# Modulation products moved to TensorE column groups, and a short convolution spread over three engines

### What does this kernel compute?

```python
for l in range(2):
    mod = silu(c) @ w_ada[l] + b_ada[l]                     # 1024 x 6144
    sh_mix, sc_mix, gt_mix, sh_mlp, sc_mlp, gt_mlp = split(mod, 6)
    h = rms_norm(x, g_pre_mix[l]) * (1 + sc_mix) + sh_mix
    x_m, z, glu_a, glu_b = split(h @ w_in[l], 4)            # 1024 x 4096
    x_c = silu(causal_depthwise_conv(x_m, w_conv_m[l], b_conv_m[l]))   # 4 taps
    q, k = per_head(x_c, w_q[l]), per_head(x_c, w_k[l]);  v = per_head(x_m, w_v[l])
    a = causal_depthwise_conv(glu_a * sigmoid(glu_b), w_dw[l], b_dw[l])  # 31 taps
    ...                                                     # mLSTM over q, k, v; norms; gates
    x = x + gt_mix * rms_norm(concat(h_m, a) @ w_out[l], g_post_mix[l])
    h = rms_norm(x, g_pre_mlp[l]) * (1 + sc_mlp) + sh_mlp
    x = x + gt_mlp * rms_norm(square(relu(h @ w_ff1[l])) @ w_ff2[l], g_post_mlp[l])
sh, sc, gt = split(silu(c_2) @ w_mod + b_mod, 3)            # 1024 x 3072
sh_c, sc_c, _ = split(silu(c_ctx) @ w_mod + b_mod, 3)       # the same for the context rows
...                                                         # the second block
```

### What was edited?

All modulation blocks now go to TensorE. The four 128-row slices of a block are four products of 32 columns of the conditioning vector by 128 x 512 weights, each in its own 32 partitions of one bank; two blocks accumulate. ScalarE copies the bank out, and four small products with a selection matrix add the four partition groups and turn them into columns; VectorE adds the bias. These steps stand at fixed places in every matrix stage (products after the first tile of a block, columns after the last). The plan of the weights changes: in the first mixer the blocks of `w_ada` stand two to each matrix stage up to the last z stage, and none stands in the output stage or is left for the MLP. In the short convolution, the first tap is a scaled copy on ScalarE from the bank, and the low part of xc is a subtraction on GpSimd.

```diff
-            gemm_blocks(f"glu_a{l}{half}", w_in, 0, DT, GLU_A + 512 * half, 1, some(2 - 2 * half, rest))
+            gemm_blocks(f"glu_a{l}{half}", w_in, 0, DT, GLU_A + 512 * half, 1, some(2, rest))
...
-            gemm_blocks(f"x_m{l}{half}", w_in, 0, DT, X_M + 512 * half, 1)
-            gemm_blocks(f"z{l}{half}", w_in, 0, DT, Z + 512 * half, 1)
+            gemm_blocks(f"x_m{l}{half}", w_in, 0, DT, X_M + 512 * half, 1, some(2, rest))
+            gemm_blocks(f"z{l}{half}", w_in, 0, DT, Z + 512 * half, 1, some(2, rest))
...
-        gemm_blocks(f"w_out{l}", A["w_out"][l], 0, 2 * DT, 0, 2, some(6, rest), 2, 1)
+        gemm_blocks(f"w_out{l}", A["w_out"][l], 0, 2 * DT, 0, 2, first=2)
...
+            def gemv_products():
+                for name, g, kh, p in gemv.take():
+                    bank = ("gemv", name, g)
+                    ps = banks.of[bank] if kh else banks.take(bank, gemv.drained(name, g))
+                    c0 = 8 if name == "mod2" else 0
...
+                    for n in range(2):
+                        s = (p + n) % RAW
+                        for k in range(2):
+                            j = 2 * n + k
+                            m = pe.e.matmul(ps[32 * j:32 * j + 32, :], cact[:, c0 + 4 * kh + j:c0 + 4 * kh + j + 32],
+                                            raw[s][:, 512 * k:512 * k + 512], start=kh == 0, stop=kh == 1)
+                        m.then_inc(raw_free[s], 1)
...
+            def gemv_columns():
+                for name, g in gemv_rows.take():
...
+                    pe.wait_ge(*row_copied.at(name, g))
+                    for n in range(4):
+                        m = pe.e.matmul(banks.of[bank][:, w * n:w * n + w], gemv_row[g % 2][:, n * P:(n + 1) * P],
+                                        gemv_sel[:, 0:w], start=True, stop=True)
...
+                        if m == 0:
+                            gemv_products()
+                        elif m == 3:
+                            gemv_columns()
...
+            def gemv_copy():
+                for name, g, p in gemv.take():
+                    act.wait_ge(raw_free[p % RAW], p // RAW + 1)
...
+                    act.e.activation(gemv_row[g % 2][:, :], banks.of["gemv", name, g][:, :], ACT.Copy).then_inc(
+                        row_copied.mark(name, g), 1)
...
+                    w = p[:, W_CONV_M + 8 * (CONV_M - 1) + n:W_CONV_M + 8 * (CONV_M - 1) + n + 1]
+                    act.e.activation(acc4[j][:, :], ps[:, :], ACT.Copy, scale=w).then_inc(conv4_first.mark(l, n), 1)
...
-                            m = dve.e.tensor_scalar(acc, wk, ck, None, ALU.mult)
-                        else:
-                            m = dve.e.scalar_tensor_tensor(acc, wk, ck, acc, ALU.mult, ALU.add)
...
-                        if back == 0:
-                            m = dve.e.tensor_scalar(acc, xf, w, None, ALU.mult)
...
-                        dve.wait_ge(*xc_hi_ready.at(l, n))
-                        dve.e.tensor_tensor(lo[:, :], acc4[n % 4][:, :], hi[:, :].bitcast(F32), ALU.subtract).then_inc(
-                            xc_ready.mark(l, n), 1)
...
+                        pool.wait_ge(*xc_hi_ready.at(l, n))
+                        pool.e.tensor_tensor(lo[:, :], acc4[n % 4][:, :], hi[:, :].bitcast(F32), ALU.subtract).then_inc(
+                            xc_ready.mark(l, n), 1)
```

More of the change, by code:

```diff
@@ L102, in weight_plan, with gemm_blocks @@
     plan = []
-    def gemm_blocks(key, w, row0, kt, col0, groups, between=(), first=0, skip=0):
+    def gemm_blocks(key, w, row0, kt, col0, groups, between=(), first=0):
         between = deque(between)
         for g in range(groups):
-            per_block = 0 if g < skip else 1 if not skip else 2
             for kh in range(kt // 4):
@@ L110, in gemm_blocks @@
                 plan.append(block((key, g, kh), w[row:row + 512, col0 + g * 512:col0 + g * 512 + 512], True))
-                for _ in range(min(per_block, len(between))):
+                if between:
                     plan.append(between.popleft())
@@ L118, in gemv_blocks @@
                 for g in range(g0, g1) for kh in range(2)]
-    for pair in (0, 2):
-        even, odd = (gemv_blocks("ada0", A["w_ada"][0], g, g + 1) for g in (pair, pair + 1))
-        plan += [b for both in zip(even, odd) for b in both]
+    plan += gemv_blocks("ada0", A["w_ada"][0], 0, 4)
     for l in range(DEPTH):
@@ L260, in build @@
         s_2, s_2c, g_2o = column(8), column(8), column(8)
-        cact = column(24)
+        cact = column(56)
         stage = at("param_rows", 90, [P, 9, P])
         x_tok = at("x_tok", 80, [P, N_CH, D])
-        gemv_acc = at("gemv_acc", 102, [P, 512])
-        gemv_part = [at(f"gemv_part{i}", 100, [P, 512], BF16, part=256 * i) for i in range(3)]
-        gemv_row = [at(f"gemv_row{i}", 98 + i, [1, T]) for i in range(2)]
+        gemv_row = [at(f"gemv_row{i}", 101 + i, [P, T]) for i in range(2)]
         y = [at(f"y{i}", 84 + i, [P, T]) for i in range(DT)]
@@ L483, in build, with __init__, drained, take @@
         class Gemv:
[L486 to L490, removed]
+            targets = {"ada0": [(mod[0], 48)], "ada1": [(mod[1], 48)], "mod2": [(mod2, 24), (mod2c, 16)]}
+            def __init__(self):
+                self.waiting = []
             def goals(self, name, g):
[L493 to L534, removed]
+                return [dst for dst, n in self.targets[name] if 4 * g < n]
+            def drained(self, name, g):
+                return mod_ready, (name, len(self.goals(name, g)) - 1, g)
+            def take(self):
+                while self.waiting:
+                    yield self.waiting.pop(0)
         class Taps:
@@ L550, in x_at @@
             return (x_even, x_odd)[n % 2].at(n) if c == "in" else x_new.at(c, n)
-        def matrix_row(g):
-            return g in (1, 3)
         order = mixer_order()
         def tensor_program():
[L559 to L571, removed]
-            def feed_piece(key, n, piece, is_split, p):
[L574 to L601, removed]
@@ new lines, in tensor_program @@
+            gemv, gemv_rows = Gemv(), Gemv()
+            def gemv_products():
[3 more added lines that the diff above has]
+                    c0 = 8 if name == "mod2" else 0
+                    pe.wait_ge(*cact_ready.at())
+                    pe.wait_ge(*consts.at("cact_pad"))
+                    for n in range(2):
+                        pe.wait_ge(*w_landed[(p + n) % RAW].at(p + n))
+                    for n in range(2):
+                        s = (p + n) % RAW
[4 more added lines that the diff above has]
+                        m.then_inc(raw_free[s], 1)
+                    if kh:
+                        gemv_rows.waiting.append((name, g))
@@ L603, in tensor_program @@
+            def feed_piece(key, n, piece, is_split, p):
+                if not is_split and n == 0:
+                    gemv.waiting.append((*key, p))
             feed = Feed(feed_piece)
@@ L1059, in tensor_program @@
             mean_square("mix0")
-            feed.first(8)
+            for n in range(8):
+                feed.first(n + 1)
+                gemv_products()
+                gemv_columns()
             feed.prefetch()
@@ L1090, in feed_piece @@
                     act.e.activation(w_hi[t][:, place], raw[s][:, 0:size], ACT.Copy).then_inc(w_hi_ready.mark(p), 1)
[L1091 to L1095, removed]
+                elif key[2] == 1 and n == 1:
+                    gemv.waiting.append((*key[:2], p))
+            gemv, copied = Gemv(), []
+            def gemv_copy():
+                for name, g, p in gemv.take():
+                    act.wait_ge(raw_free[p % RAW], p // RAW + 1)
+                    if len(copied) >= 2:
+                        act.wait_ge(*full.at("gemv", *copied[-2]))
+                    copied.append((name, g))
+                    act.e.activation(gemv_row[g % 2][:, :], banks.of["gemv", name, g][:, :], ACT.Copy).then_inc(
+                        row_copied.mark(name, g), 1)
             feed = Feed(feed_piece)
@@ L1600, in scalar_program @@
             mean_square("mix0")
-            feed.first(8)
+            for n in range(8):
+                feed.first(n + 1)
+                gemv_copy()
             feed.prefetch()
@@ L1617, in vector_program @@
         def vector_program():
-            cut_no = [0]
-            def gemv_sum(name, a):
-                return gemv_acc[:, :] if name == "ada0" else banks.of["sums", name, a][:, :]
-            def cut(name, a, g, dst):
-                acc = gemv_sum(name, a)
-                if cut_no[0]:
-                    dve.wait_ge(*full.at("gemv", *cuts_done[-1]))
-                cut_no[0] += 1
-                cuts_done.append((name, a, g))
-                for n in range(3):
-                    dve.wait_ge(*gemv_step.latest())
-                    dve.e.tensor_copy(gemv_part[n][:, :], acc).then_inc(
-                        gemv_step.mark(name, a, g, "cut" if n == 2 else ("part", n)), 1)
-                    if n < 2:
```

(92 more changed lines are left out.)

59 lines of the change are left out of this document (19 added, 40 removed).

### Where does the old version spend its time?

How to read it: one execution, slowest core, us unless ns; L and a number is a source line. 1 busy time by engine, 2 the same in 40 slices (tenths; PEclk the granted TensorE clock), 3 DMA queues, 4 the chain that set the end, 5 groups by cost and what they waited for, 6 DMA issues and landing times.

```text
span 2708.1 us, 28532 instructions
## 1 busy us (share of the span) xinstructions
PE 2370.8 (88%) x10893; PEld 1844.6 (68%) x10893; DVE 1358.8 (50%) x2320; ACT 985.5 (36%) x1607; POOL 1095.2 (40%) x596
## 2 busy tenths in 40 slices
PE   5988768879999899958888898996997888999997
PEld 2767536657888677744666777784787666888886
DVE  4899963676556339995316543314221473203322
ACT  2325545333323333536534232324222464422223
POOL 1436623534444435652353243453341331444443
PEclk8999989989999999978998999997999898999998
DMA  6522201635565232220132343332211111233331
GB/s 209 189 90 86 67 8 31 202 104 176 188 192 189 85 110 82 78 74 0 32 109 94 111 133 125 114 102 93 63 53 53 42 46 34 94 125 102 91 104 47
DMA packets 157976, 265.71 MB, mean 98 GB/s; under 512 B 27792, under 2 KB 35472, under 8 KB 157840
## 3 DMA queue, kind: packets, MB, share of 16 engines
q1 hardware_dynamic: 149488, 249.53, 29.5%
q10 hardware_dynamic: 8352, 14.35, 1.6%
HBM read 255.46 MB, written 8.39 MB: 97 GB/s over the span
## 4 chain that ended last, share of the span: by engine, by line
PE 69%; DVE 19%; ACT 5%; POOL 2%; issue 2%; DMA 2%; SPq 0%; DVEq 0%; ACTq 0%
PE bank L613 20%; PE bank L614 20%; PE bank L615 20%; DVE bank L1842 7%; DVE acc L1872 2%; DVE gemv_acc L1679 1%; POOL w_lo L2232 1%; DMA w_raw<-in_w_ada 1%; DVE y L1746 1%; PE bank L720 1%; PE bank L909 1%; DVE acc L1869 1%; PE bank L739 1%; DVE x_all L1740 1%; PE bank L895 1%
## 5 line engine op out<-in xcount | busy, mean ns | idle before, releaser
L2232 POOL TENSOR_TENSOR w_lo<-w_raw,w_hi 128x1024 fp32r<-128x1024 f32 x344 | 819.7, 2405 | 1050.5 <-ACT w_hi L1090 1049.9
L613 PE MATMUL bank<-h_hi,w_lo 128*128 128x512 f32 x1728 | 701.7, 406 | 102.6 <-POOL w_lo L2232 48.1
L614 PE MATMUL bank<-h_lo,w_hi 128*128 128x512 f32 x1728 | 687.5, 398 | 0.0
L615 PE MATMUL bank<-h_hi,w_hi 128*128 128x512 f32 x1728 | 686.5, 397 | 0.0
L1090 ACT ACTIVATE w_hi<-w_raw 128x1024 fp32r<-128x1024 f32 x344 | 343.8, 1041 | 879.4 <-PE bank L615 666.3
L613 PEld LDWEIGHTS bank<-h_hi,w_lo 128*128 128x128 f32 x1728 | 333.2, 193 | 199.2 <-issue 112.4
L615 PEld LDWEIGHTS bank<-h_hi,w_hi 128*128 128x128 f32 x1728 | 333.2, 193 | 72.2
L614 PEld LDWEIGHTS bank<-h_lo,w_hi 128*128 128x128 f32 x1728 | 333.9, 193 | 69.1 <-issue 3.1
L1842 DVE SCALAR_TENSOR_TENSOR bank<-a_pad,params,bank 128x512 f32<-128x512 f32 x406 | 276.5, 748 | 2.1
L613 PE MATMUL bank<-f_hi,w_lo 128*128 128x512 f32 x512 | 203.3, 397 | 4.3 <-DVE f_lo L1960 1.9
L615 PE MATMUL bank<-f_hi,w_hi 128*128 128x512 f32 x512 | 201.7, 394 | 0.0
(11 more groups left out here) (296 smaller groups left out, 3400.4 us busy)
## 6 DMA issues: line engine op xcount, KB each, us to landing
w_raw<-in_w_in SPq DMA_DIRECT2D x144, 512.0 KB, 3.7
w_raw<-in_w_ff SPq DMA_DIRECT2D x128, 512.0 KB, 4.1
w_raw<-in_w_ada SPq DMA_DIRECT2D x96, 512.0 KB, 4.5
w_raw<-in_w_out SPq DMA_DIRECT2D x32, 512.0 KB, 3.7
w_raw<-in_w_mod SPq DMA_DIRECT2D x24, 512.0 KB, 5.7
x_spill<-x_all ACTq DMA_DIRECT2D x3, 2048.0 KB, 8.2
x_old<-x_spill ACTq DMA_DIRECT2D x2, 2048.0 KB, 11.0
w_raw<-in_w_out_attn SPq DMA_DIRECT2D x8, 512.0 KB, 3.6
```

Source lines behind the costliest of these rows:

```text
L613: pe.e.matmul(ps, w_lo[t][:, c0:c0 + P], hi, start=first, stop=False, skip_group_check=True)
L614: pe.e.matmul(ps, w_hi[t][:, c0:c0 + P], lo, start=False, stop=False, skip_group_check=True)
L615: return pe.e.matmul(ps, w_hi[t][:, c0:c0 + P], hi, start=False, stop=last, skip_group_check=True)
L2232: pool.e.tensor_tensor(w_lo[t][:, place], raw[s][:, 0:size], w_hi[t][:, place].bitcast(F32), ALU.subtract).then_inc(raw_free[s], 1)
```

### How fast was the old version?

| | |
|---|---|
| median of 3 runs | 2704.48 us (2702.7 to 2711.1) |
| profiled execution | 2709.37 us, span 2708.1 us |
| PE (TensorE) busy | 2370.8 us, 88% |
| DVE (VectorE) busy | 1358.8 us, 50% |
| ACT (ScalarE) busy | 985.5 us, 36% |
| POOL (GpSimd) busy | 1095.2 us, 40% |
| chain that ended last | PE 69%, DVE 19%, ACT 5%, POOL 2%, issue 2%, DMA 2% |

### What was predicted before the run?

Taken as bounds: VectorE in the first mixer up to its taps' end and the second's tail, TensorE in the first MLP, transfers at the start. Gains of 50, 20, 3 and 3 us less 25 lost: 51 us, hence 2653 us (2615 to 2695).

### Did it help?

About level: a run takes 0.47% less time than it did.

The changed kernel takes 2696.29 us (median of 10 runs; 2706.65 us before on the same occasions): 0.9953 of the time before, 95% interval 0.9941 to 0.9965. It is faster, by some 10 us where 51 us were forecast, and lies just above the range. The profiled execution has a span of 2700.1 us (2708.1 before).

The account below looks back on a forecast made before the run.

Parts of the forecast that it names:

- The first mixer loses 67 us of VectorE, I count 50 us.: First mixer: 67 us leave VectorE, TensorE gains 8 x 2.9 = 23 us, remaining waits change owner; 50 us gained.
- The tail, which the prediction read as the sign of a VectorE bound: End of both mixers' taps: VectorE busy 18.45 of 20 us (TensorE 6.82) in the first; TensorE 15.44 of 40 in the second.
- The second mixer: 20 us: Second mixer: first taps and low parts, about 21 us, leave VectorE; 20 us gained.
- the 32.5 us that the prediction took for work: First mixer: multiply-adds over w_ada that the change takes off VectorE, 32.5 us of the some 67 us.
- First MLP: 25 us lost.: First MLP, TensorE full: 12 x 2.9 = 35 us added, less 6 us of old summing and a few idle microseconds.
- 0.95 was estimated: New products on TensorE: 0.95 us per set of four, from the gate products; 1.9 us for eight products.
- The rival, by which each single product costs 1.2 us: Column groups do not overlap; 144 MLP products cost some 140 us more, kernel about 2790 us; slower given 0.08.
- Second MLP: 3 us gained.: Second MLP: about 12 us added, but TensorE not full and raw weight buffers free earlier; 3 us gained.
- The start: 3 us.: Start of the kernel, where transfers bound the wait: 3 us gained.

### Why the prediction missed

The forecast was 2653 us (2615 to 2695), 51 us gained; measured were 2696.29 us against 2706.65, a ratio of 0.9953 (0.9941 to 0.9965). The direction was right, the size was not. The main cause is the first mixer, priced at 50 us and 8.4 us shorter: VectorE set its pace only in part. In the 256.7 us of its matrix products TensorE had been idle only 31.9 us, and the change gave it 13.8 us more work there, so by these busy times (an estimate) some 18 us could be gained in them at most, however much work left VectorE; 11.9 us were. The gain that was measured is that of the short convolution's first tap. With the modulations moved alone the kernel took 2708.52 us (1.0001 of before), with the first tap moved as well 2699.07 us (0.9960), with the first tap and the low part of xc moved and the modulations left on VectorE 2700.32 us (0.9957).

- **"The first mixer loses 67 us of VectorE, I count 50 us."** This step failed. The operations that left do sum to some 67 us, but VectorE's busy time up to the output product fell by 55.6 us (306.6 to 251.0), mainly as the three taps that stayed took 10.4 us more; and the mixer got 8.4 us shorter. Piece by piece: up to the first tap of the long convolution the stretch went from 60.1 to 52.7 us while VectorE's work fell from 51.0 to 11.9 us, since the first tap needs the first half of the GLU products. A run with 56.6 us of needless VectorE work in that place delayed the first tap by 16.5 us and made the kernel some 11 us slower: about 41 us were free. From the first tap to the last of q, k, v VectorE lost 16.3 us but the stretch went from 196.6 to 192.0 us: TensorE had waited 18.7 us there for VectorE, which was gone, but its own work grew from 169.46 to 185.92 us. The tail of long-convolution taps behind the last q, k, v copies is 29.2 us in both, since each stretch of the program is given a fixed count of taps. And 3.5 us were given back between the taps and the heads' output. That is -7.4 - 4.5 + 0 + 3.5 = -8.4 us.
- **The tail, which the prediction read as the sign of a VectorE bound.** Rows that show VectorE busy with the last taps and TensorE idle for some 20 us show the place of these taps in the program, not what less VectorE work elsewhere is worth. With 32 taps per mixer put earlier the tails fell from 29 to 5 us and the kernel to 2686.46 us; of each 24 us, 12 and 15 came back as longer matrix stages, and more behind the taps.
- **"The second mixer: 20 us", from 21 us of operations taken away.** It got 15.0 us shorter: 1.0 us ahead of the first tap, 7.4 from there to the last of q, k, v, and 6.6 behind the taps. VectorE's busy time from first tap to last q, k, v fell by 8.4 us, not 21, as the three taps left behind became slower, and with VectorE busy 92% of that stretch this was paid almost in full. The 6.6 us are in part luck: behind the taps the two mixers changed places in what waits for the convolution, worth about 3 us at the same granted clock (89.0 against 86.0 us, both at 0.94), and the mean granted clock of this stretch, in parts at 1.2 and in parts at 2.4 GHz, rose from 0.87 to 0.94 of the full clock.
- **Why the taps became slower.** In the changed kernel's first mixer 22 of the 24 short-convolution taps on VectorE overlap a GpSimd instruction and take 1601 ns in the mean; the two that don't take 738. Before, 13 of 24 overlapped, 1389 ns, and 11 did not, 751. Of the 48 needless multiply-adds that one run put ahead of the first tap the 14 that overlap take 2197 ns, the other 34 759. Each slowed tap ends some 0.55 us after the GpSimd instruction that it overlaps. The long convolution's taps, which read one operand from SBUF and one from a bank, take 746 and 751 ns with and without. With the low part put back on VectorE the kernel took 2699.07 us (0.9960, against 0.9953 for the change): moving it was worth next to nothing. The Trainium skill, page "SBUF — State Buffer", section "SBUF: two separate sides", says that a VectorE operation with two inputs in SBUF and a GpSimd operation that reads SBUF hold a common pair of ports by turns, each for its whole instruction. The trace agrees: two inputs in SBUF, 1601 ns against 738; one input, no difference. VectorE's old work on the modulations was dear for the same cause: 11 of its 21 multiply-adds in the first mixer overlapped GpSimd and took 2271 ns, the other 10 took 752, so some 17 of the 32.5 us that the prediction took for work were waiting.
- **"First MLP: 25 us lost."** Right: 22.2 us. TensorE got 31.7 us more work and lost its 9.7 us of idle time. Column groups overlap as the gate products did: 1.16 us for a set of four, where 0.95 was estimated. With half of the products left out, 27.3 us of TensorE, the kernel took 2670.36 us, 26 us less; this MLP had 10.9 us less and got 10.2 us shorter, so here TensorE's work is paid nearly one for one. The rival, by which each single product costs 1.2 us, did not come.
- **"Second MLP: 3 us gained."** Right way, larger: 7.7 us. Before, TensorE had waited 17.3 us there for VectorE's cut sums, in three waits; its idle time fell by 18.8 us in all, and its work grew by 10.8.
- **"The start: 3 us."** 0.3 us, less than the 2.6 us by which runs with the same start differ (64.4 to 67.0 us). The small changes elsewhere sum to about +1 us.

Open: the order of the banks was read from the program and the timeline and not changed by itself, and why the granted clock behind the taps differs between runs (0.87 to 0.94) was not tried. Why leaving out half of the products shortened the second MLP by 9.8 us, more than the 5.5 us that they took there, is not shown either.

### What carries over to other kernels?

Work taken off an engine counts only where that engine's time is on the path: before summing it, find the first instruction that the stage waits for (here the first tap) and leave out what stands ahead of it while the engine would idle, and then ask how much slack the engine that receives the work, or paces the rest, has in the same stretch. Where the program gives each stretch a fixed share of background work, freed time is not filled by itself; the share has to be raised; here that gave some 10 us, of two tails of 29 us, as earlier stages had room for only part of the taps. Moving an elementwise operation to another engine has to be priced with what it does to its neighbours.

### What was not expected of the hardware?

VectorE's multiply-add of two SBUF operands is 0.74 us alone, but 1.6 us in the mean, up to 2.76 us, beside GpSimd's subtractions; the 48 needless ones took 0.76 us alone and 2.20 us beside them. The same instruction with one operand in a bank stays at 0.75 us. Four f32 products of 32 columns in four column groups take together 1.16 us, what one product of a single column took before (19.0 us for 16).
